# Four borrowed weight buffers for the first 24 tiles, and table loads that wait for six rounded chunks

**Profiler page.** How to read it: one execution, slowest core, us unless ns; L and a number is a source line. 1 busy time by engine, 2 the same in 40 slices (tenths; PEclk the granted TensorE clock), 3 DMA queues, 4 the chain that set the end, 5 groups by cost and what they waited for, 6 DMA issues and landing times.

```text
span 479.1 us, 5791 instructions; the slowest of 8 cores (470.3 to 479.1 us)
## 1 busy us (share of the span) xinstructions
PE 440.7 (92%) x2216; PEld 369.4 (77%) x2216; DVE 336.8 (70%) x424; ACT 311.8 (65%) x429; POOL 54.9 (11%) x80
## 2 busy tenths in 40 slices
PE   2879897989999999999994999999999999999994
PEld 2858795879988778888883888888877678888882
DVE  2568557972049565857969757674499999989884
ACT  3474458968950666558677556564686797867773
POOL 3000001512610002132414100000000000000000
PEclk9979998999999999999889799999999999999999
DMA  6985999784641111121038569998899999999971
GB/s 192 270 306 162 284 310 302 238 299 133 201 135 48 46 45 49 46 71 47 0 89 273 178 188 301 347 354 285 254 312 319 321 319 317 333 337 319 323 284 44
DMA packets 29403, 103.99 MB, mean 217 GB/s; under 512 B 3616, under 2 KB 3744, under 8 KB 29376
## 3 DMA queue, kind: packets, MB, share of 16 engines
q1 hardware_dynamic: 27504, 97.66, 63.4%
q10 hardware_dynamic: 1152, 4.19, 2.7%
q0 software_dynamic: 720, 1.77, 1.2%
HBM read 103.09 MB, written 0.52 MB: 216 GB/s over the span
## 4 chain that ended last, share of the span: by engine, by line
PE 67%; DVE 16%; DMA 11%; ACT 4%; issue 1%; SPq 0%; DVEq 0%; ACTq 0%
PE ps L617 16%; DMA raw<-wstream 11%; DVE wlo L1376 8%; PE ps L571 7%; PE ps L573 7%; PE ps L572 7%; PE ps L899 6%; PE ps L594 3%; PE ps L596 3%; PE ps L595 3%; PE ps L912 2%; ACT whi L1021 2%; PE ps L628 2%; PE ps L988 2%; PE ps L990 2%; PE ps L989 2%
## 5 line engine op out<-in xcount | busy, mean ns | idle before, releaser
L1376 DVE TENSOR_TENSOR wlo<-raw,whi 128x1024 fp32r<-128x1024 f32 x170 | 205.9, 1250 | 59.0 <-ACT whi L1021 58.6
L1021 ACT ACTIVATE whi<-raw 128x1024 fp32r<-128x1024 f32 x170 | 171.0, 1054 | 47.8 <-DMA raw<-wstream 46.8
L571 PE MATMUL ps<-wlo,h_hi 128*128 128x512 f32 x168 | 69.7, 415 | 14.0 <-DVE wlo L1376 14.0
L572 PE MATMUL ps<-whi,h_hi 128*128 128x512 f32 x168 | 68.5, 408 | 0.0
L573 PE MATMUL ps<-whi,h_lo 128*128 128x512 f32 x168 | 68.4, 407 | 0.0
L571 PEld LDWEIGHTS ps<-wlo,h_hi 128*128 128x128 f32 x168 | 33.2, 198 | 23.9 <-DVE wlo L1376 16.7
L573 PEld LDWEIGHTS ps<-whi,h_lo 128*128 128x128 f32 x168 | 33.3, 198 | 7.4
L572 PEld LDWEIGHTS ps<-whi,h_hi 128*128 128x128 f32 x168 | 33.2, 198 | 6.5
L617 PE MATMUL ps<-ht_lo,whi 128*128 128x512 f32 (+3 forms) x128 | 36.6, 367 | 0.4 <-issue 0.4
L617 PE MATMUL ps<-ht_hi,whi 128*128 128x512 f32 (+3 forms) x128 | 35.8, 361 | 0.0
L617 PE MATMUL ps<-ht_hi,wlo 128*128 128x512 f32 (+3 forms) x128 | 35.6, 360 | 0.0
(11 more groups left out here) (267 smaller groups left out, 821.5 us busy)
## 6 DMA issues: line engine op xcount, KB each, us to landing
raw<-wstream SPq DMA_DIRECT2D x162, 512.0 KB, 7.1
xt_raw<-xt SPq DMA_DIRECT2D x8, 512.0 KB, 8.6
x_all<-xtok ACTq DMA_DIRECT2D x8, 512.0 KB, 5.4
raw<-xblk SPq DMA_DIRECT2D x8, 512.0 KB, 10.1
x_raw<-x3t SPq DMA_DIRECT2D x4, 256.0 KB, 9.1
x_sub<-xtok SPq DMA_DIRECT2D x2, 512.0 KB, 16.2
x<-xtok SPq DMA_DIRECT2D x1, 512.0 KB, 12.7
gain_sb<-gain SPq DMA_DIRECT2D x1, 512.0 KB, 13.6
```

The source lines that it names most:

```text
L571: pe.matmul(dst, x_hi[:, k, :], w_lo[:, kk, :], start=first, stop=False)
L572: pe.matmul(dst, x_hi[:, k, :], w_hi[:, kk, :], start=False, stop=False)
L1021: act.activation(whi[SLOT[u]][:, :], raw[SLOT[u]][:, :], ACT.Copy).then_inc(rounded, 1)
L1376: dve.tensor_tensor(wlo[s][:, :], raw[s][:, :], whi[s][:, :].bitcast(F32), ALU.subtract)\
```

**Starting point.**

| | before |
|---|---|
| median of 3 runs | 479.18 us (478.94 to 483.75) |
| profiled execution | 481.05 us, span of its slowest core 479.1 us |
| spans of the 8 cores | 470.3 to 479.1 us |
| TensorE busy | 440.7 us (92%) |
| VectorE, ScalarE, GpSimd busy | 336.8, 311.8, 54.9 us |
| HBM read | 103.09 MB, 216 GB/s over the span |

**Computes.**

```
h = rmsnorm(x);  proj = h @ w_in        # q, k, v of 3 attention groups, the linear branch, gates
attn = three dilated causal windows (dilations 1, 4, 16), 4 heads each, combined by softmax weight
o_gla = gated linear attention over chunks of 64, 4 heads
x = x + (sigmoid(ga)*(attn @ w_a) + sigmoid(gb)*(o_gla @ w_b)) @ w_out
x = x + (silu(h2 @ w_g) * (h2 @ w_u)) @ w_down;   out = rmsnorm(x)
```

**Change tried.** Four buffers, 14 to 17, are added at 16, 24, 48 and 56 KB, which is the second half of `ht_hi` and the second half of `ht_lo`. They serve units before 24 (`FIRST["v2"]`) only; with them, units 0 to 23 have ten buffers and wait for unit n - 10, and from unit 24 on there are six again. Units 6 to 9 and 16 to 19 lie in the borrowed ones; the wait of units 24 and 25 is for 14 and 15, and from unit 26 on `BEFORE[n]` is n - 6 as before. The new buffers share the `loaded` semaphores of buffers 6 to 9, which come into use much later; since their count no longer starts at zero there, units 66 to 69 lose their extra wait for `at_done` and `at_ready`. ScalarE and GpSimd wait for unit 19 (`LAST_BORROWER`) to be multiplied before they write chunk 4 of `ht_hi` and `ht_lo`. GpSimd waits for `h3_rounded` to reach 6 between the load of the identity matrix and the four table loads.

```diff
--- before.py
+++ after.py
@@ -115,15 +115,23 @@
 WV_UNIT = {part: n for n, (name, part) in enumerate(PLAN) if name == "wv"}
 
 LATE = FIRST["x"]
+
+
+BORROWED = tuple(range(LAST_SLOTS, LAST_SLOTS + 4))
+BORROWED_UNTIL = FIRST["v2"]
+LOADED_BY = (*range(LAST_SLOTS), 6, 7, 8, 9)
 LATEST = LAST["gb1"] + 1
 
 
 def slot_plan():
 
-    free = {s: -1 for s in range(EARLY_SLOTS)}
-    uses = {s: 0 for s in range(LAST_SLOTS)}
+    free = {s: -1 for s in (*range(EARLY_SLOTS), *BORROWED)}
+    uses = {}
     slot, use, before = [], [], []
     for n in range(UNITS):
+        if n == BORROWED_UNTIL:
+            for s in BORROWED:
+                del free[s]
         if n == LATE:
             free.update({s: LATE - 1 for s in range(EARLY_SLOTS, LATE_SLOTS)})
         if n == LATEST:
@@ -131,13 +139,14 @@
         s = min(free, key=lambda q: (free[q], q))
         slot.append(s)
         before.append(free[s])
-        uses[s] += 1
-        use.append(uses[s])
+        uses[LOADED_BY[s]] = uses.get(LOADED_BY[s], 0) + 1
+        use.append(uses[LOADED_BY[s]])
         free[s] = n
     return slot, use, before
 
 
 SLOT, USE, BEFORE = slot_plan()
+LAST_BORROWER = max(n for n in range(UNITS) if SLOT[n] in BORROWED)
 
 
 XT_AFTER = [FIRST["k2"] + 2 * k for k in range(KC)]
@@ -196,7 +205,7 @@
         h3_hi = sb("h3_hi", 64, [P, KC, SUB], F32R)
         h3_lo = sb("h3_lo", 72, [P, KC, SUB], F32R)
 
-        slot_kb = [80 + 8 * s for s in range(EARLY_SLOTS)] + [160, 168, 176, 36, 44, 196, 64, 72]
+        slot_kb = [80 + 8 * s for s in range(EARLY_SLOTS)] + [160, 168, 176, 36, 44, 196, 64, 72, 16, 24, 48, 56]
         raw = [sb(f"raw{s}", kb, [P, UNIT]) for s, kb in enumerate(slot_kb)]
         wlo = [sb(f"wlo{s}", kb, [P, UNIT], F32R) for s, kb in enumerate(slot_kb)]
         whi = [sb(f"whi{s}", kb + 4, [P, UNIT], F32R) for s, kb in enumerate(slot_kb)]
@@ -402,7 +411,7 @@
                     sp.wait_ge(at_done, HEADS)
                     sp.wait_ge(at_ready, 2 * HEADS)
                 src = xblk[PLAN[n][1]] if PLAN[n][0] == "x" else wstream[W_INDEX[n]]
-                sp.dma_start(raw[SLOT[n]][:, :], src).then_inc(loaded[SLOT[n]], 16)
+                sp.dma_start(raw[SLOT[n]][:, :], src).then_inc(loaded[LOADED_BY[SLOT[n]]], 16)
 
             sp.dma_start(gain1, gain1t).then_inc(gain1_loaded, 16)
             for j in range(4):
@@ -441,6 +450,7 @@
             pool.memset(eps, EPS).then_inc(consts_set, 1)
             pool.memset(one, 1.0).then_inc(consts_set, 1)
             pool.dma_start(ident[:, :], c_ident).then_inc(ident_loaded, 16)
+            pool.wait_ge(h3_rounded, 6)
             pool.dma_start(ropeq[:, :, :], c_ropeq).then_inc(rope_q_loaded, 16)
             pool.dma_start(rope3[:, :, :], c_rope3).then_inc(rope_k_loaded, 16)
             pool.dma_start(mask12[:, :, :], c_mask12).then_inc(masks_loaded, 16)
@@ -451,6 +461,8 @@
             for c in range(KC):
 
                 pool.wait_ge(ht_rounded, c + 1)
+                if c == KC // 2:
+                    pool.wait_ge(multiplied, LAST_BORROWER + 1)
                 pool.tensor_tensor(ht_lo[:, c, :], xt_raw[:, c, :], ht_hi[:, c, :].bitcast(F32), ALU.subtract)\
                     .then_inc(ht_ready, 1)
 
@@ -1017,7 +1029,7 @@
 
                 while sent[0] <= min(n, UNITS - 1):
                     u = sent[0]
-                    act.wait_ge(loaded[SLOT[u]], 16 * USE[u])
+                    act.wait_ge(loaded[LOADED_BY[SLOT[u]]], 16 * USE[u])
                     act.activation(whi[SLOT[u]][:, :], raw[SLOT[u]][:, :], ACT.Copy).then_inc(rounded, 1)
                     sent[0] += 1
 
@@ -1052,6 +1064,8 @@
             def round_all(c):
 
                 act.wait_ge(xt_loaded[c], 16)
+                if c == KC // 2:
+                    act.wait_ge(multiplied, LAST_BORROWER + 1)
                 act.activation(xt_raw[:, c, :], xt_raw[:, c, :], ACT.Copy, scale=gain1[:, c:c + 1]).then_inc(ht_gained, 1)
                 act.wait_ge(ht_gained, c + 1)
                 act.activation(ht_hi[:, c, :], xt_raw[:, c, :], ACT.Copy).then_inc(ht_rounded, 1)
```

**Predicted.** Late loads, with bandwidth idle from 30 to 50 us and full from 50 to 80, made TensorE wait, then VectorE bound at q0. 481.05 - 5.1 = 475.95 us, less 1.87 to the median, gave 474.1; range 471.0 to 479.3.

**Outcome.** Faster: a run takes 0.68% less time than it did.

The changed kernel took 0.9932 of the time before (95% interval 0.9911 to 0.9954, 19 runs of each), the median 476.7 us against 479.3. Runs in which one die is granted a lower clock are left out of every ratio, median and mean here; this kernel and the one before both have them. Of 479.2 us the ratio saves 3.3 us, 2.2 to 4.3, where 5.1 were forecast, and puts the changed kernel at 475.9 us: inside the range of 471.0 to 479.3, and inside the forecast's own spread of 472.8 to 476.4. It is a change of less than 1%, to which the prediction gave 0.49, against 0.45 for more than 1% faster. The profiled execution took 476.5 us, 4.55 less than the one before.

The account below looks back on a forecast made before the run.

Parts of the forecast that it names:

- Loads up to unit 10 do not move: Start of the load queue: unit 10 lands at 34.34 us and all before it one behind another in either kernel.
- first rival: Ahead of gq's third tile: unit 6 lands 1.2 us earlier and 3.4 us of half clock goes; 469.5 us, chance 0.12.
- Units 11 to 25 at 1.75 us a load: Load queue behind unit 10: 20 loads at 299 GB/s, so unit 25 lands at 69.3 us.
- second rival: Loads are no faster with all cores loading, 254 GB/s, unit 26 no earlier; 478 to 479.5 us, chance 0.23.
- Third rival, loads served by shares: First loads: units 4 to 9 land together near 33 us, unit 5 5 us later; 483.2 us, chance 0.10.
- q1's turn and q2's last tile, 1.46 and 3.22 us: TensorE's waits for late loads at these two places go, and 1.7 us of clock with the second.
- Unit 26 and the rotation behind it: Unit 26, again waiting for unit n - 6, lands at 72.5 us; VectorE rotates q2's queries at 74.9 instead of 79.95.
- VectorE's 5.05 us as the cut: At q0's tiles the gain is only what VectorE gains, 5.1 us, with 6.4 for TensorE alone as upper end.
- The last turn's own 1.41 stays: TensorE's 1.41 us wait ahead of the turn of q0's queries stays, as unit 34 waits for unit 28 as before.
- From the last turn to the end the length stays: Behind the turn of q0's queries core 1 still takes 372.0 us, core 6 372.6, core 7 369.8.
- GpSimd's wait 0: GpSimd's wait ahead of the table loads at the start is worth 0, between 1.2 us lost and 1.2 won.
- The carrying of core 1's sum to the median of the runs: Whole run: 475.95 us from the profiled execution, less the 1.87 by which the median lies below it, gives 474.1.

Follow-up runs that it names:

- longer loan: Changed kernel with the four borrowed buffers lent to units before 32 instead of 24; 0.9975 of the kernel before on one chip, 0.985 on the second.
- held-back chunks: Changed kernel with GpSimd's ht_lo of chunks 1 to 3 held until VectorE has split q0's last unit; 0.9953 of the kernel before.
- buffers alone: Changed kernel without GpSimd's wait ahead of the table loads; 0.9983 of the kernel before on the first chip, 0.9923 on the third.

**Where the prediction held and where it missed, point by point.**

The mechanism held: the two waits went, and the longer loan confirms what stands behind unit 26. The time lies inside the range; the gain was put 1.8 us too high. One point held partly by luck, and the term that was mis-sized is the carrying from one execution to the median of the runs, at the end of the list.

- **Loads up to unit 10 do not move.** Not quite: 33.71 us instead of 34.32 on core 1. TensorE's first turn of queries came 1.3 us earlier there (40.95 instead of 42.26), 0.5 in the mean of the cores. Unit 6 landed at 27.39 us, just before the 27.5 that was named as a sign of the first rival, but the half clock behind the wait stayed, 6.8 us of it on core 1 in both traces, so that rival's 3.4 us were not won.
- **Units 11 to 25 at 1.75 us a load.** They took 1.56: unit 25 and 19 others landed in 31.3 us, at 64.99, where 69.3 was reckoned; unit 18 at 47.6 (50), unit 22 at 57.2 (60.6). The eight cores kept up 299 to 346 GB/s each in the windows of 10 us from 30 to 60 us. The second rival needed less than 254.
- **Third rival, loads served by shares.** Unit 5 landed at 22.20 us instead of 23.91, not 5 us later. The first six loads before did land in order, but at steps of 1.8 to 4.9 us and not of 2: the pieces of `x3_raw` land between them.
- **q1's turn and q2's last tile, 1.46 and 3.22 us.** Gone, on every core of every kernel with the buffers.
- **Unit 26 and the rotation behind it.** Reckoned 72.5 and 74.9 us; the trace has 72.7 and 74.97. The sum is right and its two terms are not: the load was issued at 67.56 us, 1.8 us before the 69.3 reckoned, and took 5.2 us to land instead of 3.2. That they cancel is luck. That the rotation hangs on this load is shown by the longer loan.
- **VectorE's 5.05 us as the cut.** It was 4.98. But 0.2 us to spare was too coarse a way to see q0: TensorE came to q2's turn 8.3 us earlier (86.15 to 77.82), so 2.6 us of new waits stand ahead of q0's tiles on core 1. They were on the list of what would show VectorE as the bound sooner; what the held-back chunks add is that without GpSimd's work beside VectorE they are gone.
- **The last turn's own 1.41 stays.** Missed: 0.52. With that and the earlier start, the last turn came 6.3 us earlier, not 5.1.
- **From the last turn to the end the length stays.** In the mean of the cores, yes: 372.0 and 371.8 us. On core 1 it grew from 372.0 to 373.8, with one more stretch of 3.4 us at half clock behind the last turn. So 6.3 became 4.55.
- **GpSimd's wait 0.** Held, as far as the runs tell, which is to about 1 us.
- **The carrying of core 1's sum to the median of the runs.** This is the term that was mis-sized. In the profiled executions the gain was 4.55 of the 5.1; the rest was lost here. The prediction took 1.87 us off the profiled time to reach the median, but the changed kernel's profiled execution, 476.5, lies 0.2 below its median of 476.7. The execution profiled before lay 1.7 us above its own median of 479.3, and its slowest core was no fair sample of what the change removes. No core had more of it than core 1: 4.7 us of waits from 33 to 80 us and 1.7 of clock, where the mean of its eight cores was 3.2 us of waits. After the change, what differs between the cores is when unit 6 lands: the four on which it landed last (27.4 to 28.3 us; cores 1, 2, 4 and 6) have spans of 471.8 to 474.5 us, the other four (24.8 to 26.6) of 465.2 to 471.6. Core 4 idled 5.14 us ahead of it and then ran 6.8 us at half clock, and its last turn came only 1.4 us earlier than before. The change hardly touches any of this.
- **What stays open of that.** The mean core gained 4.0 us, and 3.6 with the buffers alone, on two chips, the slowest 3.3 in the comparison of 19 runs. But on those two chips the slowest core gained no less than the mean one: 5.3 us (3.2 to 7.3) on the second, and 0.9923, 3.7 us, with the buffers alone on the third. So the forecast's 5.1 is excluded by the long comparison alone, and that the slowest core as a rule gains less than the mean is not shown.

**What to carry to other kernels.**

When a stretch of idle load bandwidth is followed by a stretch where loads are the bound, a few more buffers in memory that is written later are worth the waits that they remove, and no more than the next engine allows: look for the first load that is again held by the old number of buffers, and for what stands behind it. Look at all cores before taking the size from the slowest core of one execution: here that core had 4.7 us of the waits that the change removes, and the mean of the eight 3.2. Moving small loads out of the way of the first tiles, or changing the order among loads that must all land before the same tile, gained nothing measurable here.

**What the runs showed of the hardware.**

- A VectorE subtraction or product of 1024 elements per partition takes 1.21 us by itself. Beside a GpSimd subtraction of the same size that had begun before it, it took up to 3.4 us, and ended 1.07 to 1.09 us after GpSimd's in all 31 cases in the changed kernel's trace in which it took over 1.4 us.
- One of three chips granted 0.81 of TensorE's clock for 62 to 155 us of the run, beside full and half; there the kernel before took 489.7 us instead of 479 to 482, and most of the change's gain did not reach the slowest core.
- With all eight cores loading, each kept up 325 to 346 GB/s in both windows from 30 to 50 us.
